# A cap of three queued weight blocks, and a tail cut by tiles and column pieces

**Profiler page.** The page is one execution under the profiler, slowest core; times in us unless marked ns, Lnnn a source line. Parts: engine busy times, 40 slices in busy tenths (PEclk is TensorE's granted clock), DMA queues, the critical chain, the costliest instruction groups (busy, mean ns, idle before and its releaser), DMA issues.

```text
span 298.4 us, 8912 instructions; the slowest of 8 cores (290.3 to 298.4 us)
## 1 busy us (share of the span) xinstructions
PE 253.1 (85%) x4015; PEld 234.6 (79%) x4015; DVE 142.3 (48%) x302; ACT 88.2 (30%) x192; POOL 9.5 (3%) x33
## 2 busy tenths in 40 slices
PE   0799999989999989999899999554996666599982
PEld 0699989989999989999778998553986666589961
DVE  2692636895845585868838211004143222122543
ACT  4661614523202234202734212003232111013232
POOL 8111000000000000000000000000000000000000
PEclk9999999986999999999999999979599999979999
DMA  7999996239887444499147279999999999800001
GB/s 164 289 288 348 331 341 227 85 97 308 254 232 217 131 141 143 142 289 315 36 141 222 104 260 281 352 318 350 334 343 307 320 332 334 310 16 4 2 2 35
DMA packets 20258, 65.24 MB, mean 219 GB/s; under 512 B 3379, under 2 KB 3515, under 8 KB 20221
## 3 DMA queue, kind: packets, MB, share of 16 engines
q1 hardware_dynamic: 20221, 64.68, 68.3%
HBM read 64.41 MB, written 0.26 MB: 217 GB/s over the span
## 4 chain that ended last, share of the span: by engine, by line
PE 72%; DVE 10%; issue 9%; ACT 4%; DMA 3%; SPq 1%; DVEq 0%; ACTq 0%
PE ps L1205 29%; PE ps L1196 8%; PE ps L1197 7%; PE ps L1198 7%; PE ps L1617 6%; DMA x<-x_t_d 3%; PE ps L1186 3%; PE ps L1420 2%; DVE conv L870 2%; PE ps L1473 1%; DVE weights_lo L793 1%; PE ps L1500 1%; PE ps L1331 1%; PE ps L1470 1%; PE ps L1502 1%
## 5 line engine op out<-in xcount | busy, mean ns | idle before, releaser
L1196 PE MATMUL ps<-x_hi,weights_hi 128*128 128x264 f32 (+1 forms) x208 | 65.1, 313 | 9.9 <-DVE weights_lo L793 8.6
L1197 PE MATMUL ps<-x_lo,weights_hi 128*128 128x264 f32 (+1 forms) x208 | 62.2, 299 | 0.0
L1198 PE MATMUL ps<-x_hi,weights_lo 128*128 128x264 f32 (+1 forms) x208 | 62.0, 298 | 0.0
L1205 PE MATMUL ps<-x_t,block 128*64 128x66 f32 x1408 | 48.4, 231 | 15.0 <-issue 13.8
L1205 PEld LDWEIGHTS ps<-x_t,block 128*64 128x64 f32 x1408 | 47.6, 146 | 13.5 <-issue 12.9
L1196 PEld LDWEIGHTS ps<-x_hi,weights_hi 128*128 128x128 f32 (+1 forms) x208 | 41.2, 198 | 12.3 <-issue 8.7
L1197 PEld LDWEIGHTS ps<-x_lo,weights_hi 128*128 128x128 f32 (+1 forms) x208 | 41.4, 199 | 0.1
L1198 PEld LDWEIGHTS ps<-x_hi,weights_lo 128*128 128x128 f32 (+1 forms) x208 | 41.2, 198 | 0.0
L1161 DVE SCALAR_TENSOR_TENSOR act<-ffn_tanh,ffn_conv 128x128 f32<-128x128 f32 x11 | 3.2, 292 | 47.8 <-ACT ffn_tanh L762 47.8
L751 ACT ACTIVATE ffn_conv<-ps,halved_gate_taps 128x64 f32<-128x64 f32 x22 | 7.7, 401 | 60.3 <-PE ps L1205 60.3
L870 DVE SCALAR_TENSOR_TENSOR conv<-xpad,halved_taps,conv 128x528 f32<-128x528 f32 x30 | 23.1, 769 | 1.1
(11 more groups left out here) (224 smaller groups left out, 356.2 us busy)
## 6 DMA issues: line engine op xcount, KB each, us to landing
block<-w_up_d SPq DMA_DIRECT2D x44, 512.0 KB, 11.0
block<-w_dn_d SPq DMA_DIRECT2D x22, 512.0 KB, 13.9
block<-w_out_d SPq DMA_DIRECT2D x16, 512.0 KB, 4.7
block<-w_xs_d SPq DMA_DIRECT2D x8, 512.0 KB, 13.5
block<-w_z_d SPq DMA_DIRECT2D x8, 512.0 KB, 17.3
x<-x_t_d SPq DMA_DIRECT2D x8, 264.0 KB, 8.6
block<-w_uq_d SPq DMA_DIRECT2D x4, 512.0 KB, 5.5
block<-w_q_d SPq DMA_DIRECT2D x4, 384.0 KB, 9.8
```

Source lines behind the costliest of these rows:

```text
L1196: mm(out, hi[:, w], xhi[:, k, c0:c1], start=k == 0, stop=False)
L1197: mm(out, hi[:, w], xlo[:, k, c0:c1], start=False, stop=False)
L1198: ins = mm(out, lo[:, w], xhi[:, k, c0:c1], start=False, stop=k == KD - 1)
L1205: ins = mm(ps[h * OWN:(h + 1) * OWN, bank, c:c + width], w[:, h * OWN:(h + 1) * OWN], rhs, start=start, stop=stop, skip_group_check=True)
```

**Timings so far.**

- median of 2 runs: 296.64 us (295.74 to 297.53)
- profiled execution, its own time: 300.13 us
- span of its slowest core (7): 298.4 us
- spans of the others: 290.3 to 296.6 us
- busy: PE, PEld, DVE, ACT, POOL: 85%, 79%, 48%, 30%, 3%
- chain that ended last: PE 72%, DVE 10%, issue 9%, ACT 4%, DMA 3%
- read from memory: 64.41 MB, 217 GB/s over the span
- DMA issues of up, down, out blocks: 44, 22, 16 of 512 KB; 11.0, 13.9, 4.7 us to landing
- DMA queues: q1 (all loads) 20,221 packets; q8 "instruction" 31 packets, 0.51 MB

**Reference program.**

```
hn = rms_norm(h);  q_c, kv_c, k_pe, z, xbc, dt = split(hn @ w_in)
attn = mla(q_c, kv_c, k_pe)            # 8 heads of multi-head latent attention
ssm  = ssd(z, xbc, dt)                 # 16 heads of Mamba-2, chunk 128
h = h + rms_norm(concat(rms_norm(attn), ssm) @ w_out)
hn = rms_norm(h)
u = causal_dwconv3(hn @ w_up) + b;  g, v = split(u)      # w_up: 1024 x 5632
h = h + rms_norm((silu(g) * v) @ w_down)                 # w_down: 2816 x 1024
```

**Patch.**

1. `QUEUED = 3`. From block B0 on, SP waits ahead of each weight load until the block three places earlier in `STREAM` has landed. The wait comes behind the one for the home. The x tiles, the tables, the gains and the stores have no such wait of their own, but stand in the same queue.
2. In the FFN, ACT does tanh of chunk c-1 ahead of the taps of chunk c, not behind them.
3. The last chunk (10) goes by tiles. Its tiles 0 and 2 are in one PSUM bank, 1 and 3 in the next; ACT takes the taps in the order 0, 2, 1, 3; DVE does `last_tile(0)`, `last_gate(0)`, `last_tile(1)`, `last_gate(1)`, each for one gate tile and one value tile; tanh is done for each alone. PE does down(20), both pieces, once gate 0 is done, then down(21), piece 0 and piece 1, once gate 1 is.
4. The last DVE step and the store go by column pieces of 256 on all 128 partitions: two DVE steps, and four DMAs of 64 KB in place of two of 128 KB.

```diff
+QUEUED = 3
...
+                if i >= AT["B0"]:
+                    sp.wait_ge(*landed(STREAM[i - QUEUED][0]))
                 sp.dma_start(ring[PLAN[i]][:, 0:width], weights[name]).then_inc(s_land[PLAN[i]], 16)
...
             for h in range(2):
+                c0, c1 = PIECES[h]
                 sp.wait_ge(s_y, h + 1)
-                sp.dma_start(y_t[:, h * BANK:(h + 1) * BANK], y_out[h * OWN:(h + 1) * OWN, :]).then_inc(s_out, 16)
-            sp.wait_ge(s_out, 32)
+                for b in range(2):
+                    sp.dma_start(y_t[:, b * BANK + c0:b * BANK + c1], y_out[b * OWN:(b + 1) * OWN, c0:c1])\
+                        .then_inc(s_out, 16)
+            sp.wait_ge(s_out, 64)
...
+        def up_bank(c, t):
+            return UP_BANKS[(c + (t % 2 if c == UPC - 1 else 0)) % 4]
...
-            for c in range(UPC + 1):
-                if c < UPC:
-                    first_taps(c)
+            for c in range(UPC):
                 if c:
                     b = c - 1
                     act.wait_ge(s_fconv, b + 1)
                     if b >= 2:
                         act.wait_ge(s_actf, b - 1)
                     sc.activation(th[b % 2][:, :, :], cv[b % 2][:, 0:2, :], ACT.Tanh).then_inc(s_fth, 1)
+                first_taps(c)
...
+            for i in range(2):
+                b = UPC - 1
+                act.wait_ge(s_fconv, UPC + i)
+                act.wait_ge(s_actf, b - 1)
+                sc.activation(th[b % 2][:, i, :], cv[b % 2][:, i, :], ACT.Tanh).then_inc(s_fth, 1)
...
-            for c in range(UPC):
+            for c in range(UPC - 1):
                 ffn_chunk(c)
                 gate(c)
+            last_tile(0)
+            last_gate(0)
+            last_tile(1)
+            last_gate(1)
...
-            for h in range(2):
-                rows_h = slice(h * OWN, (h + 1) * OWN)
-                ve.scalar_tensor_tensor(y_out[rows_h, :], y_out[rows_h, :], stat[rows_h, ST_LAST + 4:ST_LAST + 5],
-                                        h1_own[rows_h, :], ALU.mult, ALU.add).then_inc(s_y, 1)
+            for c0, c1 in PIECES:
+                ve.scalar_tensor_tensor(y_out[:, c0:c1], y_out[:, c0:c1], col(ST_LAST + 4), h1_own[:, c0:c1], ALU.mult,
+                                        ALU.add).then_inc(s_y, 1)
...
                 if c >= 4:
-                    pe.wait_ge(s_fconv, c - 3)
+                    pe.wait_ge(s_fconv, c - 3 + (c == UPC - 1))
...
             pe.wait_ge(s_actf, UPC)
-            last = (KF - 2, KF - 1)
-            for j in last:
-                ins = down(j, (0,))
-            ins.then_inc(s_down, 1)
-            for j in last:
-                down(j, (1,)).then_inc(s_used, 1)
+            down(KF - 2, (0, 1)).then_inc(s_used, 1)
+            pe.wait_ge(s_actf, UPC + 1)
+            down(KF - 1, (0,)).then_inc(s_down, 1)
+            down(KF - 1, (1,)).then_inc(s_used, 1)
```

More of the change, by code:

```diff
@@ L744, in first_taps @@
                     act.wait_ge(s_actf, b - 1)
-                src, dst = ps[:, UP_BANKS[b % 4], :], cv[b % 2]
-                for i in range(4):
+                dst = cv[b % 2]
+                for i in (0, 1, 2, 3) if b < UPC - 1 else (0, 2, 1, 3):
                     j = 2 * b + i % 2
@@ L750, in first_taps @@
                                 vec[:, V_FB + KF + j:V_FB + KF + j + 1]))
+                    src = ps[:, up_bank(b, i), :]
                     sc.activation(dst[:, i, :], src[:, i * WIN + 2:i * WIN + 2 + OWN], ACT.Identity, scale=w, bias=bias)\
                         .then_inc(s_tap, 1)
-            for c in range(UPC + 1):
-                if c < UPC:
-                    first_taps(c)
+            for c in range(UPC):
                 if c:
@@ L1163, in gate, with last_tile, last_gate @@
                 ve.tensor_tensor(a, a, dst[:, 2:4, :], ALU.mult).then_inc(s_actf, 1)
-            for c in range(UPC):
+            def last_tile(i):
+                b = UPC - 1
+                j = 2 * b + i
+                src, dst = ps[:, up_bank(b, i), :], cv[b % 2]
+                dve.wait_ge(s_tap, 4 * b + 2 + 2 * i)
+                for t in (1, 0):
+                    for p in (i, 2 + i):
+                        w = vecf[:, t, j:j + 1] if p < 2 else \
+                            vec[:, V_FW + t * CF + KF + j:V_FW + t * CF + KF + j + 1]
+                        ins = ve.scalar_tensor_tensor(dst[:, p, :], src[:, p * WIN + t:p * WIN + t + OWN], w, dst[:, p, :],
+                                                      ALU.mult, ALU.add)
+                        if t == 0 and p > 1:
+                            ins.then_inc(s_fconv, 1)
+                        else:
+                            step(ins)
+                    if t:
+                        done()
+            def last_gate(i):
+                b = UPC - 1
+                dst, a = cv[b % 2], act_t[:, 2 * b + i, :]
+                dve.wait_ge(s_fth, UPC + i)
+                dve.wait_ge(s_fconv, UPC + i)
+                step(ve.scalar_tensor_tensor(a, th[b % 2][:, i, :], 1.0, dst[:, i, :], ALU.add, ALU.mult))
+                done()
+                ve.tensor_tensor(a, a, dst[:, 2 + i, :], ALU.mult).then_inc(s_actf, 1)
+            for c in range(UPC - 1):
                 ffn_chunk(c)
                 gate(c)
+            last_tile(0)
+            last_gate(0)
+            last_tile(1)
+            last_gate(1)
             dve.wait_ge(s_gain, 32)
@@ L1606, in up @@
                             c0 = kk * BANK + t * P
-                            ins = halves(UP_BANKS[c % 4], t * WIN, WIN, w[:, c0:c0 + P], x2[:, 2 * i + kk, :],
-                                         i == 0 and kk == 0 and t == 0, i == 3 and kk == 1)
+                            ins = halves(up_bank(c, t), t * WIN, WIN, w[:, c0:c0 + P], x2[:, 2 * i + kk, :],
+                                         i == 0 and kk == 0 and t <= (c == UPC - 1), i == 3 and kk == 1)
                     ins.then_inc(s_used, 1)
```

**Forecast.** PE was taken to be bound by instruction fetches queued behind weight loads. Savings of 4.8 (output projection), 10.4 (FFN), 2.6 (clock) and 1.0 (tail) sum to 18.8 us, giving 278 us from the 296.6 median; range 272 to 290.

**Outcome.** Faster: a run takes 4.6% less time than it did.

The changed kernel takes 284.49 us (median of 11 runs, 281.71 to 286.93), the kernel before 297.65 us beside it (10 runs). The ratio is 0.954, with a 95% interval of 0.951 to 0.958: 13 us faster. The profiled execution took 282.5 us against 300.1 before, with a span of 280.8 against 298.4: 17.6 us less. The forecast was 278.0 in a range of 272 to 290, from a sum of 18.8. In some executions, whatever the kernel, the cores of one die show a lower granted clock and the time is some per cent longer; the ratios in this document compare executions without that.

A forecast was written before the change was run, and what follows sets the result against it.

The forecast's parts named there:

- What bounds: PE's 21.2 us of unnamed waits, output projection to FFN, are instruction fetches, 256 per packet, through the weights' DMA engines.
- the stalls don't hang on the depth: Rival: packet waits as long behind three blocks as nine, or stalls have another cause; 295.6 us; 0.20 including a halfway case.
- L: Time for PE's next 256 instructions to come: 7.05 to 7.29 us under a deep queue, 5.2 (4.6 to 5.8) capped.
- None over 2.5 us: Sign: the unnamed waits of PE at L1205 fall to 4 to 10 us, no single one over 2.5.
- Clock: Matmuls behind long stalls in output projection and FFN regain full granted clock: 2.6 us saved (0 to 2.6).
- I cost the cap's bandwidth at nothing.: Weight loads under the cap: three in flight keep the rate, a lone block needing 3.4 us against 3.3 still queued.
- under the 280: Sign of being wrong: load rate between 186 and 262 us falls under 280 GB/s; over 300 was expected.
- PE's lag: In the FFN PE runs behind its weights, covering bandwidth errors: last up block landed by 254.8 us, needed near 265.
- Rival 2: Three blocks don't fill the engines: 2.47 us per block, 311 us; chance 0.15, of which 0.07 ends slower.
- The tail: Last up matmul to the end, 12.8 us: 1.3 saved by earlier tanh and tiles, 0.3 lost in last step; net 1.0.
- The sum against the median: The 18.8 us saving was set against the unprofiled median, 296.6 us, not the profiled 300.1: 277.8, or 278.
- The early cap, the homes: Early loads: B0 delayed to about 27 us, needed at 36.5. Rival: homes space the loads, cap does nothing; 0.03.

The follow-up runs named there:

- shift by half a set: Kernel before plus 32 small float32 matmuls at PE's start, half of 256 instructions; time not given; stall behind the 23rd attention matmul moved behind the 86th.
- wide kernel: Kernel before with each window product as one matmul of 128 output rows, not two of 64: 359.9 us (1.203); the same in the changed kernel: 369.5 us.

**Why the prediction was right, and where not.**

**What bounds.** Right, and the core of the forecast: the unnamed waits are the fetch of PE's instructions, 256 at a time, by packets in the same engines as the weights. The shift by half a set shows it, and so does the wide kernel where the queue is deep. The rival "the stalls don't hang on the depth" fell with the cap of three against five. The Trainium skill (Runtime: NRT & Kernel Launch, Instruction fetch mechanics) has blocks of 16 KiB, 256 instructions, fetched while the one before is executed, which the trace agrees with, and their cost mostly hidden, which it does not: 21.2 us of 298. By the Trainium skill (DMA: Bandwidth & Descriptors, Queues, rings and completion order) each engine takes the queue rows in turn, packet by packet. In this trace that did not make the wait independent of the depth: some 1.4 us with two blocks queued, 4.3 to 4.6 with five and more.

**L.** Predicted 5.2 us under the cap. Measured: 2.9 us to the packet (median) and 2.4 on from it, 5.3. The spread was wider than my ends of 4.6 and 5.8: single sets took 7.0 us (219.96 to 226.95 on core 3). So was the spread under a deep queue: the stalled sets of core 7 before took 6.5 to 7.7 us, where I had read 7.05 to 7.29 from two of them; the first (189.33 to 197.00) is 7.67. The stalls left are so 7.2 us on core 3 and 9.4 on core 7, where 6.0 were predicted; the saving 12 to 14 us in place of 15.2. None over 2.5 us was a sign that I had named; core 7 has one of 3.0.

**Clock.** 2.6 us predicted; the 107 matmuls took 3.38 us at a granted clock of 1.00, so the larger part (1.6) came, and with no 3.3 us stall left the second had no occasion.

**"I cost the cap's bandwidth at nothing."** This step failed. The rate fell from 322 to 281 GB/s, 1.63 to 1.87 us per block, and the last load landed at 273.1 us on core 3, not by 268. On core 7 it is 277 GB/s, under the 280 that I had named as a sign of being wrong. I had reasoned from a lone block's 3.4 us against two blocks' 3.3 us; under load a block took 5.5 us from issue to landing, three in flight, and 5.5 / 3 = 1.83 is close to the 1.87 measured. The cover that I named, PE's lag, took most of it. What it did not take: on core 3 up(10) ended at 267.6 and the end came 13.2 us later, where it is 12.0 on core 0, which had no DMA in its chain: 1.2 us. Rival 2 had the right mechanism and not its size: it put 2.47 us per block, 0.84 above the 1.63, and 0.24 above came. A cap of two came near it, with 2.32 us per block and a loss of 4%, where the rival had a loss of over 2% from 2.3 on.

**The tail.** 1.0 predicted, 0.9 measured. Up to the sums it gained 1.4, and the last step lost 0.5: from the first residual step to the end 4.8 us in place of 4.2. Two points were mis-read: the table load does stand in the chain, and the loss in the last step was 0.5, not 0.3. Under the cap most of the gain is lost again where the loads set the end: from the end of up(10) to the end it is 12.8 to 12.9 us on all eight cores with the cap and the old tail, and in the changed kernel 11.9 to 12.1 on cores 0, 1, 4 and 5, but 12.7 to 13.2 on cores 2, 3, 6 and 7, which end on a load.

**The sum against the median.** From one profiled execution to the other 17.6 us, against 18.8, and that they are so close is in part luck. By stretches, core 7 before against core 3 after: the first stall begins at 186.45 and at 184.29, 2.2 us of the gain that the cap does not explain, since the cores reach this point between 181 and 188 us in whatever kernel; from there to the end of up(10) it is 99.1 and 83.3, 15.8 us, where 17.8 were forecast for stalls and clock; and from there to the end 12.8 and 13.2, 0.4 us lost where 1.0 were to be gained. In the mean of the eight cores the middle stretch fell from 96.3 to 83.8, by 12.5 us. From median to median it is 13.2. I had set the saving against a median of two runs, 3.5 us below the profiled execution; over ten runs that median rose to 297.7, and the unprofiled runs of the changed kernel are 2 us above its profiled one, not below. Of the 6.5 us between the forecast of 278.0 and the 284.49, 1.2 are the sum's (18.8 against 17.6); the other 5.3 are this step, which set 17.6 us of profiled time equal to 12.2 us of medians (296.64 to 284.49). What makes the profiled executions differ so from the others was not tested.

**The early cap, the homes.** Costed at nothing, and nothing it was: 0.955 with the early loads uncapped, 0.954 with them capped.

**What to carry to other kernels.**

When PE shows unnamed gaps of 1 to 4 us at equal counts of instructions while a deep DMA queue is running, look for a queue "instruction" whose packets stand between them: here PE waited for its instructions, and a long queue of prefetches that nobody needed yet cost more than it hid. Cap the loads in flight, and sweep the cap: here five was worth under 1%, three gave 5%, two lost 4%, as the stalls fall and the rate of the loads falls too. The cap was cheap here because PE was behind its loads; where it caught up with them, they set the end.

**What was not expected of the hardware.**

- The wait of the instruction packet is 0.1 to 0.4 us with idle DMA engines, grows with the blocks queued, and stays near 4.4 us from five on: it is the same behind five blocks (4.3) as behind nine or more (4.4 to 4.6).
- Loads in halves of 64 partitions moved 249 GB/s (one run), in halves of columns (2 KB pieces) 311, whole 325.
- Two float32 matmuls of 64 output rows each took 117 ns for a 128 x 128 piece of weights and 66 columns (128 MATMULs of 32 such pairs in 3.74 us), one of 128 rows 224 ns at the same granted clock of 1.00 (16 MATMULs in 1.79 us, two to a product).
- In the wide kernel, with PE busy without a gap, the granted clock from 240 to 277 us was 0.50 on the slowest core and 0.57 to 0.80 on the others, and 0.50 again on the slowest core with the cap.
